# Two decoder layers on one core: written-out layers, respread modulation loads, an inverse turned by transposition, and an earlier rotation

### What is the reference?

```python
mod = einsum('bd,ldm->lbm', silu(c), w_ada) + b_ada      # six modulation vectors per layer
for l in range(2):
    h = rms_norm(x, norm1_g[l]) * (1 + scale1) + shift1
    p = h @ w_in[l]                                      # 1024 x 3200 columns, three groups of heads
    # RWKV-7: S = S*w + (S @ -kk) (kk*a)^T + v k^T, y = S r, per token, 6 heads of 64
    # retention: q, k = rotary(q), rotary(k); chunks of 128, scores * decay, 6 heads of 64
    # pooling: causal means over windows of 2, 4, 8, 16
    x = x + gate1 * (concat(y_rwkv, y_ret, y_pool) @ w_out[l])
    h = rms_norm(x, norm2_g[l]) * (1 + scale2) + shift2
    x = x + gate2 * moe_ffn(h, ...)                      # 8 of 64 experts per token, and a shared one
out = rms_norm(x, final_g)
```

### What was edited?

All engines' outer loops over the two layers become Python loops, so each layer's instructions are written out. The modulation items between the projection's weights are spread as 2, 1, 2, 1, ... instead of 2 each at first, and VectorE's steps for them move accordingly. T^T is no longer updated by a product of its own at each level: TensorE transposes T and ScalarE copies it out of PSUM; at the last level only T^T is updated. The first T is built without a first T^T. The rotation products are issued inside the projection, behind steps 10 and 11, and the modulation sums behind the retention scores. The core of the diff:

```diff
-MOD_ITEMS_AFTER = (2, 2, 2, 2, 2, 2, 1, 1, 1, 1, 0, 0, 0)
+MOD_ITEMS_AFTER = (2, 1, 2, 1, 2, 1, 2, 1, 2, 1, 1, 0, 0)
...
-            with sp.Fori(0, L) as l:
+            for l in range(L):
...
+                for n in range(NT):
+                    act.wait_ge(S["vret_full"], n + 1)
+                    copy(vret[:, n, :], bank[4 + n][:, 0:384], "vret_copied")
                 act.wait_ge(S["mod_handed"], 1)
                 copy(modr, bank[7][:, 0:T], "mod_handed")
...
+                with act.Fori(0, 6) as lv:
+                    for g in range(4):
+                        act.wait_ge(S["level_full"], lv * 12 + (2 * g + 2))
+                        copy(sysTT[:, 3 * g:3 * g + 3, :],
+                             bank[4 + g][:, 0:384].rearrange("p (c t) -> p c t", c=C), "tt_kept")
...
-                for m in range(12):
+                for m in range(9):
                     mod_item(m)
...
-                mod_item(12)
+                mod_item(9)
+                mod_item(10)
...
-                mod_item(13)
+                mod_item(11)
...
-                mod_item(14)
+                mod_item(12)
+                mod_item(13)
...
                 tell(last, "bonus_in")
+                mod_item(14)
                 mod_item(15)
...
                     dve.wait_ge(S["rot_full"], i + 1)
-                    dve.wait_ge(S["p_copied"], N_IN)
+                    dve.wait_ge(S["p_copied"], 9)
...
                 for g in range(4):
+                    gg = slice(3 * g, 3 * g + 3)
                     dve.wait_ge(S["mab_full"], 4 + g + 1)
                     tell(masked(sysT, g, 4 + g, K("below1")), "mab_kept")
-                dve.wait_ge(S["mab_kept"], 8)
-                for g in range(4):
-                    gg = slice(3 * g, 3 * g + 3)
-                    eye = K("ident").unsqueeze(1).to_broadcast([P, C, P])
-                    v.tensor_tensor(sysT[:, gg, :], sysT[:, gg, :], eye, ALU.add)
-                    link(v.tensor_tensor(sysTT[:, gg, :], sysM[:, gg, :],
-                                         K("above1").unsqueeze(1).to_broadcast([P, C, P]), ALU.mult))
-                    tell(v.tensor_tensor(sysTT[:, gg, :], sysTT[:, gg, :], eye, ALU.add), "t_kept")
+                    dve.wait_ge(S["mab_kept"], 4 + g + 1)
+                    tell(v.tensor_tensor(sysT[:, gg, :], sysT[:, gg, :],
+                                         K("ident").unsqueeze(1).to_broadcast([P, C, P]), ALU.add), "t_kept")
...
-                        dve.wait_ge(S["t_full"], lv * 4 + g + 1)
-                        one = added(sysTT, g, 4 + g % 2 * 2)
-                        if not last_level:
-                            one = added(sysT, g, 5 + g % 2 * 2)
-                        tell(one, "t_kept")
+                        dve.wait_ge(S["level_full"], lv * 12 + (8 + g + 1))
+                        tell(added(sysTT if last_level else sysT, g, 4 + g), "t_kept")
...
+                def rotate(i):
+
+                    for j in range(2):
+                        last = mm(bank[4 + i % 2][:, j * T:j * T + T], K("rot"), pT[:, RQ + 2 * i + j, 1:T + 1])
+                    last.then_inc(S["rot_full"], 1)
...
                         block_sums(L6, 2, 3, "bonus_sum")
+                        pe.wait_ge(S["g_copied"], 1)
+                        rotate(0)
+                        rotate(1)
                     elif i == 11:
...
-                pe.wait_ge(S["p_copied"], N_IN)
-                pe.wait_ge(S["mod_used"], N_MOD)
-                sum_rows(modsum, 4, 7).then_inc(S["mod_handed"], 1)
-                pe.wait_ge(S["g_copied"], 1)
-                for i in range(3):
-                    if i == 2:
                         pe.wait_ge(S["rot_used"], 1)
-                    for j in range(2):
-                        last = mm(bank[4 + i % 2][:, j * T:j * T + T], K("rot"), pT[:, RQ + 2 * i + j, 1:T + 1])
-                    last.then_inc(S["rot_full"], 1)
-                pe.wait_ge(S["mod_handed"], 2)
-                turn_sums(7, T, modr).then_inc(S["mod_handed"], 1)
-                next_rows(l, range(0, 4), 6)
-                pe.wait_ge(S["rotated"], 1)
-                pe.wait_ge(S["bonus_ready"], 1)
-                pe.wait_ge(S["btok_copied"], 2)
+                        rotate(2)
...
+                pe.wait_ge(S["rotated"], 1)
+                pe.wait_ge(S["btok_copied"], 2)
                 for g in range(4):
                     inner(pTv, pTv, RK, RQ, g, g).then_inc(S["ret_scores"], 1)
...
+                pe.wait_ge(S["mod_used"], N_MOD)
+                sum_rows(modsum, 4, 7).then_inc(S["mod_handed"], 1)
+                pe.wait_ge(S["mod_handed"], 2)
+                turn_sums(7, T, modr).then_inc(S["mod_handed"], 1)
                 pe.wait_ge(S["kret_scaled"], 1)
+                next_rows(l, range(0, 4), 6)
...
                 def level(lv, last_level):
                     for g in range(4):
+                        if g == 3 and isinstance(lv, int) and lv == 0:
+                            pe.wait_ge(S["next_handed"], l * 8 + 8)
+                            pe.sem_inc(S["sync_steps"], 1)
                         pe.wait_ge(S["t_kept"], lv * 4 + (g + 1))
                         for c in range(C):
                             q = 3 * g + c
                             last = mm(bank[g][:, c * P:c * P + P], sysM[:, q, :], sysT[:, q, :])
-                        last.then_inc(S["z_full"], 1)
+                        last.then_inc(S["level_full"], 1)
+                        for c in range(C):
+                            last = turn(bank[4 + g][:, c * P:c * P + P], sysT[:, 3 * g + c, :])
+                        last.then_inc(S["level_full"], 1)
                     for g in range(4):
                         pe.wait_ge(S["z_kept"], lv * 4 + (g + 1))
-                        pe.wait_ge(S["t_kept"], lv * 4 + (g + 3))
+                        pe.wait_ge(S["tt_kept"], lv * 4 + (g + 1))
                         for c in range(C):
                             q = 3 * g + c
-                            last = mm(bank[4 + g % 2 * 2][:, c * P:c * P + P], sysZ[:, q, :], sysTT[:, q, :])
-                        if not last_level:
-                            for c in range(C):
-                                q = 3 * g + c
-                                last = mm(bank[5 + g % 2 * 2][:, c * P:c * P + P], sysTT[:, q, :], sysZ[:, q, :])
-                        last.then_inc(S["t_full"], 1)
+                            pair = (sysZ, sysTT) if last_level else (sysTT, sysZ)
+                            last = mm(bank[4 + g][:, c * P:c * P + P], pair[0][:, q, :], pair[1][:, q, :])
+                        last.then_inc(S["level_full"], 1)
...
-                with pe.Fori(0, 5) as lv:
+                level(0, False)
+                with pe.Fori(1, 5) as lv:
                     level(lv, False)
                 level(5, True)
```

More of the change, by code:

```diff
@@ L107, in constants @@
         parts[f"below{n}"] = m.astype(f)
-        if n == 1:
-            parts["above1"] = m.T.astype(f)
     parts["cos"] = np.cos(ang)
@@ L265, in hybrid_trunk @@
             vret_full vret_copied kret_full kret_scaled ret_state ret_state_kept ret_y_full ret_y_copied
-            ret_squares ret_sums ret_clamped ret_rms gate_tanh mab_full mab_kept z_full z_kept t_full t_kept
+            ret_squares ret_sums ret_clamped ret_rms gate_tanh mab_full mab_kept level_full z_kept tt_kept t_kept
             m_full m_kept x_full x_copied u_full u_copied s_full s_kept y_full y_copied y_mean y_centred
@@ L323, in next_layer @@
             eng.wait_ge(cleared, l + 2)
+            eng.sem_inc(S["sync_steps"], 1)
         @block.sync
@@ L377, in _ @@
                             sp.wait_ge(mix_used, l * N_PE + before + m + 1)
+                            sp.sem_inc(S["sync_steps"], 1)
                     load_item(l, i)
@@ L423, in _ @@
                     sp.nop()
-                with sp.If(l < L - 1):
+                if l < L - 1:
                     for i in range(EARLY_ITEMS):
-                        load_item((l + 1) & 1, i)
-                with sp.Else():
-                    sp.nop()
+                        load_item(l + 1, i)
                 sp.wait_ge(arrived, 4 * l + 4)
@@ L442, in _ @@
         def _(pool):
-            with pool.Fori(0, L) as l:
+            for l in range(L):
                 pool.wait_ge(S["p_copied"], N_IN)
@@ L534, in _ @@
             turned_sums(3, 0, 2, nextmod).then_inc(S["next_handed"], 1)
-            with act.Fori(0, L) as l:
+            for l in range(L):
                 modulate(0)
@@ L544, in _ @@
                 load(wrt[:, :, :], w_router[l, :, :].rearrange("(k p) n -> p k n", p=P))
-                load(rbias[:, :], router_bias[bass.ds(l, 1), :].to_broadcast([P, NEXP]))
+                load(rbias[:, :], router_bias[l:l + 1, :].to_broadcast([P, NEXP]))
                 act.wait_ge(S["poolw_zeroed"], 1)
@@ L606, in _ @@
                 copy(nextr[0], bank[6][:, 0:T], "next_handed")
-                for n in range(NT):
```

(57 more changed lines are left out.)

### What did one profiled run look like?

One profiled execution on the slowest core, in us unless ns is written; L12 is line 12 of the kernel. 1 busy time (PEld: TensorE's weight loads), 2 busy tenths in 40 slices (PEclk: granted clock), 3 DMA queues, 4 the chain that ended last, 5 costly groups with the idle time before them and its releaser, 6 DMA issues.

```text
span 1719.7 us, 29088 instructions
## 1 busy us (share of the span) xinstructions
PE 1639.5 (95%) x11856; PEld 1212.1 (70%) x11856; DVE 575.1 (33%) x1109; ACT 380.2 (22%) x715; POOL 19.4 (1%) x26
## 2 busy tenths in 40 slices
PE   3998999999999999999989989999999999999997
PEld 2786988766666666666657869887666666666665
DVE  6584865211111111111125848652111111111113
ACT  2032013122222222222121320121222222222222
POOL 0002000000000000000000020000000000000000
PEclk8998999999999999999999989999999999999999
DMA  9985111799999999995768851116999999999952
GB/s 384 376 293 180 49 50 50 298 418 416 418 419 417 418 418 417 417 400 209 268 246 300 318 196 49 50 50 263 417 417 418 418 418 417 418 418 417 401 243 99
DMA packets 128484, 528.17 MB, mean 307 GB/s; under 512 B 11350, under 2 KB 51228, under 8 KB 86812
## 3 DMA queue, kind: packets, MB, share of 16 engines
q1 hardware_dynamic: 124240, 525.47, 76.9%
q10 hardware_dynamic: 4172, 1.68, 0.4%
HBM read 526.07 MB, written 1.05 MB: 307 GB/s over the span
## 4 chain that ended last, share of the span: by engine, by line
PE 88%; DMA 4%; DVE 4%; ACT 1%; issue 1%; ACTq 1%; SPq 0%; PEld 0%; DVEq 0%; PEldq 0%
PE bank L1217 85%; PE bank L1220 3%; DMA ring<-in_w_in 2%; DMA con<-in_consts 2%; DMA ring<-in_we_up 1%; DVE scratch L944 1%; ACT scratch L497 1%; ACTq L540 0%; DVE scratch L913 0%; ACT hT L520 0%; DVE scratch L916 0%; DVE scratch L965 0%; DVE scratch L911 0%; DVE scratch L962 0%; DVE scratch L963 0%
## 5 line engine op out<-in xcount | busy, mean ns | idle before, releaser
L1217 PE MATMUL bank<-scratch 128*64 128x256 f32 (+6 forms) x4104 | 517.6, 377 | 17.0 <-DVE scratch L918 5.1
L1217 PEld LDWEIGHTS bank<-scratch 128*64 128x64 f32 (+2 forms) x4104 | 340.0, 158 | 180.3 <-issue 81.8
L497 ACT COPY scratch<-bank 128x512 f32<-128x512 f32 (+2 forms) x293 | 161.7, 558 | 1018.1 <-PE bank L1217 976.3
L1217 PE MATMUL bank<-ring,scratch 128*64 128x256 f32 (+1 forms) x2800 | 379.6, 426 | 4.3 <-DMA ring<-in_we_up 2.8
L1217 PEld LDWEIGHTS bank<-ring,scratch 128*64 128x64 f32 x2800 | 199.3, 138 | 164.7 <-issue 82.9
L1217 PE MATMUL bank<-hT,ring 128*128 128x256 f32 x1184 | 267.9, 386 | 18.5 <-ACT hT L520 11.3
L1217 PEld LDWEIGHTS bank<-hT,ring 128*128 128x128 f32 x1184 | 227.5, 194 | 53.9 <-issue 11.8
L1133 DVE SCALAR_TENSOR_TENSOR y_lower<-bank,scratch,y_upper 128x512 fp32r<-128x512 f32 x128 | 96.1, 751 | 329.4 <-ACT y_upper L682 329.4
L1123 DVE TENSOR_REDUCE scratch<-bank 64x1 f32<-64x2 f32 x64 | 9.7, 151 | 404.6 <-PE bank L1217 404.6
L1217 PE MATMUL bank<-onehots_turned,y_upper 128*128 128x256 f32 x512 | 130.3, 293 | 3.1 <-DVE y_lower L1133 3.1
L1217 PE MATMUL bank<-onehots_turned,y_lower 128*128 128x256 f32 x512 | 124.9, 282 | 0.0
(11 more groups left out here) (209 smaller groups left out, 944.8 us busy)
## 6 DMA issues: line engine op xcount, KB each, us to landing
ring<-in_we_gate SPq DMA_DIRECT2D x70, 1024.0 KB, 9.6
ring<-in_we_up SPq DMA_DIRECT2D x70, 1024.0 KB, 13.8
ring<-in_we_down SPq DMA_DIRECT2D x70, 1024.0 KB, 11.8
scratch<-in_we_gate SPq DMA_DIRECT2D x64, 1024.0 KB, 9.9
scratch<-in_we_up SPq DMA_DIRECT2D x64, 1024.0 KB, 13.9
scratch<-in_we_down SPq DMA_DIRECT2D x64, 1024.0 KB, 12.4
ring<-in_w_ada SPq DMA_DIRECT2D x48, 1024.0 KB, 9.5
ring<-in_w_in SPq DMA_DIRECT2D x24, 1024.0 KB, 9.0
```

The costliest lines, as they stand in the source:

```text
L497: nc.scalar.copy(out_, in_).then_inc(S[told], 1)
L1217: return nc.tensor.matmul(out_, lhsT, rhs, start=start, stop=stop, **kw)
```

### How long did it take before?

| | before |
|---|---|
| median of the timed runs | 1716.4 us |
| the profiled execution, its span | 1721.53 us, 1719.7 us |
| TensorE matmul busy | 1639.5 us (95%) |
| VectorE busy | 575.1 us (33%) |
| ScalarE busy | 380.2 us (22%) |
| HBM read | 526.07 MB, 307 GB/s |

### What was expected?

TensorE was taken to bound the mixing part of each layer. Terms of 5.3 + 3.5 + 4 + 2 = 14.8 us per layer, 29.6 in all, led from 1716.4 to 1687 us, range 1670 to 1705.

### Faster or slower?

Faster: a run takes 2.9% less time than it did.

The kernel after the change takes 1665.56 us (median of 4 runs, 1663.97 to 1666.68), the one before 1715.23 us (4 runs, 1707.94 to 1719.44). The ratio is 0.971, with a 95% interval from 0.9687 to 0.9734; the medians lie 49.7 us apart. The forecast was 1687 us with a range from 1670 to 1705 us: the direction held, but the gain of 29.6 us that it summed up was too small by 20 us.

What follows compares the result with a forecast made beforehand.

Steps and rivals of the forecast that it cites:

- savings in the mixing part reach the end whole: Expert stage behind the mixing part: streams the same weights, starts when mixing ends, so savings reach the end whole, twice.
- The inverse: Triangular inverse on TensorE: fewer records save 5.3 us per layer, one VectorE step per group at its start 3.5 us.
- The rotation: Waits up to the retention scores: rotation under the projection, modulation sums filling later waits, estimated at 4 us per layer.
- The spread modulation items: Projection: of 3.0 us per layer waiting for projection weights, 2 us come back; the wait for h stays.
- VectorE's three further modulation steps: VectorE's chain before the keys: three more steps of 2.35 us fit its slack, no loss counted.
- The layers written out: Outer loop over the two layers, written out: nothing counted.
- The rival: Inverse: transpositions drop its remaining 36 us per layer to 1.2 GHz, adding 72 us, about 1759 us; chance of slower 0.05.

### Why the forecast had the direction and missed the size

The main cause of the gain is that TensorE, which sets the end of the mixing part in both layers, does less, stands idle less, and, where idle time went, keeps its full clock more of the time. The forecast missed by 20 us, and most by this last point: it priced idle time at its own length, and the half clock behind it, some 9 us, not at all. Four parts of the change, each put alone into the kernel before, gave 20.0 us (the new inverse), 16.3 us (the rotation inside the projection), 8.0 us (the modulation items spread) and 4.6 us (the layers written out). They sum to 48.9 us; the whole change gave 49.7 us. Each of the four is known to some 4 to 7 us only, so that the parts neither help nor hinder one another is shown no closer than that.

**That savings in the mixing part reach the end whole** held. The expert stage of layer 1, from its first expert product to the parameter transposition behind it, takes 561.87 us before and 562.69 us after. It starts 24.6 us earlier, and 0.8 us of that is lost in it.

**The inverse** was forecast at 5.3 us per layer for fewer records and 3.5 us for its start, 8.8 together. The traces show 9.6 us in each layer: from its first product to the modulation rows behind it 53.58 us became 44.95, and the first product follows 0.97 us closer on what stands ahead of it. Counting recorded matmuls at 0.111 us each, two per float32 product and one per transposition, was the right way to cost it: a level that took 8.08 us takes 6.67, 1.41 us less where 1.33 were counted. The new ScalarE copies of 0.48 us fit beneath TensorE, one per us.

**The rotation** is the step that failed most. Moving the rotation products into the projection, with the sums of the modulation rows behind the retention scores, was sized at 4 us per layer, from the idle waits alone, 8 us in all; with nothing else changed it gave 16.3 us. The waits came out at 3.85 us per layer by the traces, close to an estimate that had added up only one of them, of 2.54 us. What the step left out stands beside the waits in the same 20 us: a mean clock of 0.78. In the kernel before, TensorE idled 2.5 us ahead of the retention scores, and the granted clock fell from 1.00 to 0.50, the 1.2 GHz level, for some 10 us: the scores took 3.52 us instead of 1.93, nine transpositions 2.19 instead of 1.20. The forecast used that clock only for a way to end slower, and not to ask what would come back if the idle time went. Behind a later wait of 1.46 us it fell again, and six records took 2.93 us instead of 1.57. This cost some 5.3 us in layer 1 and 4.0 in layer 2 of that trace. What shows that it is the clock is a kernel in which nothing was moved and twelve dummy products were put into the first wait: it took 1705.41 us against 1714.40, 9.0 us less, for more work, with a clock of 1.00 from that wait to the inverse in both layers. Even the full change does not always keep the clock: in layer 2 of its trace the later wait of 1.46 us still brought 0.50 and cost 1.4 us.

**The spread modulation items** were sized at 2 us per layer, 4 in all; alone they gave 8.0 us. The term had two errors. Only layer 1 was read, with 3.0 us of waits for projection weights, of which 2 were counted; over both layers it is 6.4 us, and all but 0.5 us went. And each wait was taken at no more than its own length, although behind each one the next step also starts 0.27 us later than the wait explains. That VectorE's three further modulation steps cost nothing held.

**The layers written out** were counted at nothing; alone they gave 4.6 us. The jump back at the end of the loop kept VectorE silent for 5.84 us at the seam of the layers, with the releaser "issue", and TensorE waited 7.98 us for the first activations of layer 2, 2.44 us after. That row stands in the trace of the kernel before, and the forecast did not draw on it. By the traces the layers written out close the seam by 5.6 us and bring 1.3 us more, because the clock of 0.50 behind the long wait lasts less long; the median gain of 4.6 us has an interval from 1.7 to 8.9 us. The Trainium skill, "Runtime: NRT & Kernel Launch", section "Instruction fetch mechanics", says that instructions are fetched ahead in sequence only, and that a taken branch to a place outside what is held must wait for a fetch. The gap of 5.84 us with the loop and 0.23 us without agrees with that; that the time went into fetching is not shown by a run here, only that it goes with the loop.

**The rival**, that transpositions would let the clock fall in the inverse and bring 1759 us, did not come: the granted clock is 1.00 in the inverse after, in both layers. The forecast let 36 us of each inverse slow down for it; the levels are 360 records of 0.111 us, 40 us, so by its own terms the rival was priced too low. The Trainium skill, "TensorE: Matmul & The Clock Gate", section "Part 4: PE-mode transpose", says that a transposition does not count as TensorE activity for the clock in the way a matmul does. With 12 transpositions among the 60 records of a level, the trace shows a clock of 1.00 and no loss; how large their share may grow was not tried.

Summed with what was measured alone instead, the forecast would have been 1715.23 less 48.9, 1666 us.

What stays open: why the clock falls behind a wait in one place and not in another with a wait of the same length. The 9 us that the clock gave back are a mean over executions and not a fixed price.

### What carries over to other kernels?

Idle time of the engine that bounds a stage can be worth more than its length: price the wait, the late start of the work behind it (0.27 us here), and, for TensorE, the work that follows at half clock. A granted clock under 1.00 in a window is a cost that may be won back by closing the gap ahead of it, and dummy products in the gap are a cheap way to find out how much. Read the seam between passes of a long loop on every engine, and do it for each pass; a forecast from the first layer alone missed half of the waits for weights. And when a trace is cut into stretches, give the gap at each cut to the part that causes it: 1 us per layer of the new inverse lay ahead of its first product.

### What the hardware did that was not expected

- The same wait at the same place, 2.52 and 2.53 us, left the granted clock at 1.00 in one layer and let it fall to 0.50 in the other, within one execution (the retention scores behind it took 1.93 and 2.96 us). In four kernels that all kept this wait, the scores took 3.52, 2.16, 3.18, 1.93, 1.93, 2.96, 3.52 and 2.33 us in their two layers. A gap thus costs a varying sum.
- The run times bear this out, as far as they go: 28 runs of the kernel before spread over 10.6 us (1707.71 to 1718.26), the longer ones at the lower mean clock (0.975 against 0.983), and the 4 beside the change over 11.5 us; 4 runs of the one after spread over 2.7 us. A trace of one execution carries that chance too; of the 57.5 us between the two spans, some 6 us are the clock in layer 2 behind the inverse, in code that the change leaves alone: 85.93 us at a mean clock of 0.92 before, 79.77 us at 1.00 after.
- Adding 12 products to each layer made the kernel 9.0 us faster.
